# Causal attention of a hybrid decoder layer on eight cores: diagonal slots merged and interleaved, fillers placed by an account of engine time, chunks in another order in later passes

## The diff under test

The diagonal pieces 384 and 128 queries wide become one slot, so a head has `4j+3` slots instead of `4j+4`, and there are 1088 slots instead of 1152. The diagonal slots now stand between the first full ones, not at the end of the head. The chunks of passes 1 to 3 come in the order 2, 0, 3, 1, 4, 5, 6, 7; the output is written in that order of chunks. The fixed positions of the fillers are replaced by a loop over the slots that keeps an account of the time of ScalarE, TensorE and VectorE and sets a filler (at most three in a slot) where TensorE has time left by it, or where a key is due; it also chooses the bank. In the exponential's program, the wait for the values of three slots back now stands ahead of the wait for the scores. Matmul columns are the same in sum.

```diff
@@ -570,87 +570,149 @@
             return where[en][1] + 1
 
 
-        slots = [(p, j, hh, s) for p in range(4) for j in range(NSL) for hh in range(2) for s in range(4 * j + 4)]
+        def chunk_kinds(j):
+
+            diag = [("d", (2,)), ("d", (0,)), ("d", (1, 3))] if j else [("d", (0,)), ("d", (2,)), ("d", (1, 3))]
+            full = [("f", s) for s in range(4 * j)]
+            out = []
+            for s in range(max(len(full), 3)):
+                out += full[s:s + 1] + diag[s:s + 1]
+            return out
+
+        def last_slot(j):
+            return 4 * j + 2
+
+        kinds = [chunk_kinds(j) for j in range(NSL)]
+        later = [2, 0, 3, 1, 4, 5, 6, 7] if NSL == 8 else list(range(NSL))
+        chunks = [(p, j) for p in range(4) for j in (range(NSL) if p == 0 else later)]
+        cidx = {ch: m for m, ch in enumerate(chunks)}
+        slots = [(p, j, hh, s) for p, j in chunks for hh in range(2) for s in range(4 * j + 3)]
         sidx = {sl: k for k, sl in enumerate(slots)}
         NS = len(slots)
 
-        def slot_blocks(k):
+        def slot_pieces(k):
+
 
             p, j, hh, s = slots[k]
-            if s < 4 * j:
-                return [(2 * s, 0), (2 * s + 1, 0)], False
-            g = s - 4 * j
-            return [(8 * j + g, 128 * g), (8 * j + 4 + g, 128 * g)], True
+            kind, what = kinds[j][s]
+            if kind == "f":
+                return [((2 * what, 2 * what + 1), 0, 0)], False
+            at, out = 0, []
+            for g in what:
+                out.append(((8 * j + g, 8 * j + 4 + g), 128 * g, at))
+                at += 512 - 128 * g
+            return out, True
+
+        def slot_width(k):
+            return sum(512 - c0 for _, c0, _ in slot_pieces(k)[0])
 
         fill = {k: [] for k in range(-1, NS + 1)}
-        for c in range(NSL):
-            for p in range(4):
-                ent = [("kn", p, 2 * c), ("v", p, 2 * c), ("kn", p, 2 * c + 1), ("v", p, 2 * c + 1)]
-                for n, en in enumerate(ent):
-                    if p == 0 and c == 0:
-                        continue
-                    if p == 3 and c <= NSL - 3:
-                        k = sidx[(2, NSL - 1, 1, 6 + 4 * c + n)]
-                    elif p == 3:
-                        k = sidx[(3, 0, 0, 0)] + 4 * (c - NSL + 2) + n
-                    elif p >= 1 and c <= NSL // 2 - 1:
-                        k = sidx[(p - 1, NSL - 1, 1, 5 * c + 5 * n // 4 + 6)]
-                    else:
-                        first = sidx[(p, c - 1, 0, 0)]
-                        k = first + (2 * n + 1) * 8 * c // 8
-                    fill[k].append(en)
         gy_at, on_at, ob_at = {}, {}, {}
         last_piece = {}
-        cur = 50.0
-        pace = (sidx[(2, NSL - 1, 1, 0)] - 4 - cur) / (32 * NSL)
-        for j in range(NSL):
-            for n in range(32):
-                fill[int(cur)].append(("os", j, n // 8, n // 4 % 2, n % 4))
-                last_piece[("os", 4 * j + n // 8)] = int(cur)
-                cur += pace
-        cur = sidx[(3, 1, 0, 0)] + 6.0
-        pace = (NS - 2 - cur) / (32 * (NSL - 1))
-        for j in range(NSL - 1):
-            for n in range(32):
-                cur = max(cur, sidx[(3, j, 1, 4 * j + 3)] + 7.0)
-                k = int(cur)
-                i, hf, pc = n // 8, n // 4 % 2, n % 4
-                if n == 0:
-                    gy_at[k - 3] = j
-                fill[k].append(("op", j, i, hf, pc))
-                if n % 8 == 7:
-                    last_piece[("op", 4 * j + i)] = k
-                    if i % 2 == 1:
-                        on_at.setdefault(min(k + 6, NS), []).append(2 * j + i // 2)
-                        ob_at.setdefault(min(k + 8, NS), []).extend([4 * j + i - 1, 4 * j + i])
-                cur += pace
+        fb = {}
+        taken = {b: 0 for b in s_ff}
+
+        keys = []
+        users = {}
+        for k in range(NS):
+            for kbs, _, _ in slot_pieces(k)[0]:
+                for kb in kbs:
+                    users.setdefault((slots[k][0], kb // 4), []).append(k)
+        for p in range(4):
+            for t in range(2 if p == 0 else 0, 2 * NSL):
+                first = 0 if p == 0 else users[(p - 1, t)][-1]
+                due = users[(p, t)][0] - 6
+                keys.append((("kn", p, t), first, due))
+                keys.append((("v", p, t), first, due))
+        keys.sort(key=lambda en: (en[2], en[0][2], en[0][0]))
+
+        def act_units(k):
+            return slot_width(k) * 1.667 + 67.0
+
+        def pe_units(k):
+            pieces, diag = slot_pieces(k)
+            return sum(4 * (0.4167 * (512 - c0) + 2.5) + (56.0 if diag else 0.0) for _, c0, _ in pieces)
+
+        UNIT, LEAD = 216.0, 500.0
+        os_from, os_to = 44, sidx[(3, later[0], 1, 0)]
+        split = [("os", j, i, hf) for j in range(NSL) for i in range(4) for hf in range(2)]
+        split += [("op", j, i, hf) for j in range(NSL - 1) for i in range(4) for hf in range(2)]
+        n_os = 8 * NSL
+
+        def split_free(n):
+            return os_from if n < n_os else sidx[(3, later[split[n][1]], 1, last_slot(later[split[n][1]]))] + 7
+
+        cut = os_to
+        share = {}
+        for part, (lo, hi, more) in enumerate(((0, cut, 4 * n_os + len(keys) - 4), (cut, NS - 10, 4 * (len(split) - n_os) + 8))):
+            share[part] = (sum(pe_units(k) for k in range(lo, hi)) + UNIT * more) / sum(act_units(k) for k in range(lo, hi))
+        debt, at_split, at_piece, open_bank = 0.0, 0, 0, None
+        ready = {6: 0.0, 7: 0.0}
+        now, reader = 0.0, 0.0
+        norms = []
+
+        for k in range(NS):
+            p, j, hh, s = slots[k]
+            debt = min(debt + share[0 if k < cut else 1] * act_units(k) - pe_units(k), 5 * UNIT)
+            urgent = any(due <= k + 2 * n + 2 for n, (en, first, due) in enumerate(keys))
+            n_here = 0
+            reader = max(reader, now)
+            if s == last_slot(j):
+                reader += 1400.0
+                if hh == 1:
+                    norms += [k + 1, k + 2]
+            while n_here < 3 and (debt >= 0.5 * UNIT or urgent or at_split // n_os and k >= NS - 10):
+                spare = [b for b in ready if b != open_bank and (ready[b] <= now or urgent)]
+                if keys and keys[0][1] <= k and spare and (reader <= now + 1500.0 or urgent):
+                    en = keys.pop(0)[0]
+                    b = min(spare, key=lambda b: ready[b])
+                    fb[en] = (b, taken[b])
+                    taken[b] += 1
+                    reader = max(reader, now + 1300.0) + (1400.0 if en[0] == "kn" else 700.0)
+                    ready[b] = reader - LEAD
+                    fill[k].append(en)
+                    urgent = False
+                elif at_split < len(split) and (open_bank is not None or split_free(at_split) <= k and spare):
+                    if open_bank is None:
+                        open_bank = min(spare, key=lambda b: ready[b])
+                        fb[split[at_split]] = (open_bank, taken[open_bank])
+                        taken[open_bank] += 1
+                    kind, jj, i, hf = split[at_split]
+                    if kind == "op" and i == 0 and hf == 0 and at_piece == 0:
+                        gy_at[k - 3] = jj
+                    fill[k].append((kind, jj, i, hf, at_piece))
+                    at_piece += 1
+                    if at_piece == 4:
+                        reader = max(reader, now + 1300.0) + (700.0 if kind == "os" or hf == 0 else 2000.0)
+                        ready[open_bank] = reader - LEAD
+                        at_piece, open_bank = 0, None
+                        at_split += 1
+                        if hf == 1:
+                            last_piece[(kind, 4 * jj + i)] = k
+                            if kind == "op" and i % 2 == 1:
+                                on_at.setdefault(min(k + 6, NS), []).append(2 * jj + i // 2)
+                                ob_at.setdefault(min(k + 8, NS), []).extend([4 * jj + i - 1, 4 * jj + i])
+                                reader += 0.0
+                    urgent = False
+                else:
+                    break
+                debt -= UNIT
+                n_here += 1
+            for n in norms:
+                if n == k:
+                    reader += 2200.0
+            now += max(act_units(k), pe_units(k) + UNIT * n_here)
+        assert not keys and at_split == len(split), (keys, at_split)
+
         for g in range(8):
             last_piece[("op", 4 * NSL - 4 + g // 2)] = NS
+            b = (6, 7, 0, 1, 2, 3)[g % 6]
+            fb[("op", NSL - 1, g // 2, g % 2)] = (b, taken[b])
+            taken[b] += 1
         tail = [(g, pc) for g in range(6) for pc in range(3)] + [(g, 3) for g in range(6)] + [(g, pc) for g in (6, 7) for pc in range(4)]
         for g, pc in tail:
             fill[NS].append(("op", NSL - 1, g // 2, g % 2, pc))
         gy_at[NS - 4] = NSL - 1
-
-
-        fb = {}
-        taken = {b: 0 for b in s_ff}
```

(98 more changed lines are left out.)

## The program it belongs to

```python
def mla_group(q_lat, kv_lat, k_rope, positions, q_a_norm, w_q_b, kv_a_norm, w_kv_b):
    B, S, _ = q_lat.shape
    q = (rmsnorm(q_lat, q_a_norm) @ w_q_b).reshape(B, S, MLA_HEADS, MLA_NOPE + MLA_ROPE)
    q_nope, q_pe = q[..., :MLA_NOPE], rope(q[..., MLA_NOPE:], positions)
    kv = (rmsnorm(kv_lat, kv_a_norm) @ w_kv_b).reshape(B, S, MLA_HEADS, MLA_NOPE + MLA_V)
    k_nope, v = kv[..., :MLA_NOPE], kv[..., MLA_NOPE:]
    k_pe = rope(k_rope, positions)
...
        s = (jnp.einsum('bqhd,bkhd->bhqk', qn, k_nope)
             + jnp.einsum('bqhr,bkr->bhqk', qp, k_pe)).astype(jnp.float32) * scale
        mask = key_idx[None, :] <= q_idx[:, None]
        s = jnp.where(mask[None, None], s, -jnp.inf)
        p = jax.nn.softmax(s, axis=-1).astype(v.dtype)
        return jnp.einsum('bhqk,bkhd->bqhd', p, v)
...
def reference(x, positions, norm_gain, w_in, q_a_norm, w_q_b, kv_a_norm, w_kv_b,
              sinks, rel_bias, w_out, final_norm):
    for layer in range(DEPTH):
        h = rmsnorm(x, norm_gain[layer])
        proj = h @ w_in[layer]
        q_lat, kv_lat, k_rope, q_s, k_s, v_s, gate = jnp.split(proj, offs, axis=-1)
        o_a = mla_group(q_lat, kv_lat, k_rope, positions, q_a_norm[layer], w_q_b[layer],
                        kv_a_norm[layer], w_kv_b[layer])
        o_b = swa_group(q_s, k_s, v_s, positions, rel_bias, sinks[layer])
        y = jnp.concatenate([o_a, o_b], axis=-1) * jax.nn.silu(gate)
        x = x + y @ w_out[layer]
    return rmsnorm(x, final_norm)
```

## Where the time went without the edit

| | before |
|---|---|
| time, median of 3 executions | 1719.18 us (1723.66, 1719.18, 1717.41) |
| span of the profiled execution, slowest core (core 2) | 1716.1 us |
| spans of the 8 cores in it | 1704.6 to 1716.1 us |
| own time of the profiled execution | not recorded; its span lies 3.1 us under the median |
| granted TensorE clock, mean, by core | 0.979 to 0.982 |
| PE, ACT, DVE busy, share of the span | 92%, 84%, 55% |
| exponentials of the attention (L1114) | 1152 instructions, 1054.5 us |
| chain that ended last | PE 77%, DVE 9%, ACT 6% |

### Its profile

How to read it: one execution, slowest core, us unless ns; L and a number is a source line. 1 busy time by engine, 2 the same in 40 slices (tenths; PEclk the granted TensorE clock), 3 DMA queues, 4 the chain that set the end, 5 groups by cost and what they waited for, 6 DMA issues and landing times.

```text
span 1716.1 us, 27009 instructions; the slowest of 8 cores (1704.6 to 1716.1 us)
## 1 busy us (share of the span) xinstructions
PE 1573.5 (92%) x7943; PEld 699.2 (41%) x8096; DVE 950.0 (55%) x1262; ACT 1442.3 (84%) x1792; POOL 238.9 (14%) x195
## 2 busy tenths in 40 slices
PE   3899999999988999998899999899999979999994
PEld 1334444444434444443344443344444444444442
DVE  6877888988876432225443312643322477555546
ACT  3588787888768999997899999799999968999992
POOL 2034444544670000000000000000000000000000
PEclk8999999999998999999999999999999989999997
DMA  7943324422236111121221202221121104333223
GB/s 186 227 147 118 115 98 142 139 100 96 70 88 171 37 56 50 44 68 31 67 70 56 68 25 68 62 57 50 56 68 56 38 13 136 117 111 115 107 110 137
DMA packets 41947, 153.05 MB, mean 89 GB/s; under 512 B 5584, under 2 KB 6224, under 8 KB 39376
## 3 DMA queue, kind: packets, MB, share of 16 engines
q1 hardware_dynamic: 40800, 143.85, 25.8%
q0 software_dynamic: 1008, 7.47, 2.5%
HBM read 105.82 MB, written 52.95 MB: 93 GB/s over the span
## 4 chain that ended last, share of the span: by engine, by line
PE 77%; DVE 9%; ACT 6%; issue 4%; DMA 2%; POOL 0%; DVEq 0%; SPq 0%; ACTq 0%; POOLq 0%
PE psx L970 26%; PE psx L993 24%; PE psx L839 13%; PE psx L953 5%; ACT pt L1114 5%; PE psx L862 2%; PE psx L893 2%; PE psx L852 1%; DVE rc L1366 1%; PE psx L903 1%; PE psx L882 1%; DMA xt<-xt 1%; PE psx L942 1%; DVE hx L1167 1%; DVE kt L1304 1%
## 5 line engine op out<-in xcount | busy, mean ns | idle before, releaser
L1114 ACT ACTIVATE pt<-psx 128x1024 bf16<-128x1024 f32 (+3 forms) x1152 | 1054.5, 951 | 105.0 <-PE psx L970 76.5
L970 PE MATMUL psx<-qr,kt 128*128 128x512 bf16 (+3 forms) x2252 | 649.5, 362 | 37.8 <-ACT pt L1114 27.1
L993 PE MATMUL psx<-pt,vp 128*128 128x512 bf16 (+3 forms) x2262 | 637.1, 362 | 3.3 <-issue 0.2
L970 PEld LDWEIGHTS psx<-qr,kt 128*128 128x128 bf16 x2304 | 198.1, 97 | 342.2 <-issue 244.4
L993 PEld LDWEIGHTS psx<-pt,vp 128*128 128x128 bf16 x2304 | 222.2, 98 | 226.3 <-issue 3.0
L1320 DVE TENSOR_TENSOR rr<-psx,xo 128x512 f32<-128x512 f32 x128 | 88.0, 690 | 286.0 <-PE psx L953 283.8
L1460 POOL TENSOR_TENSOR ps<-px,eb 128x512 bf16<-128x512 f32 x128 | 176.8, 1400 | 165.6 <-ACT px L1083 134.7
L953 PE MATMUL psx<-wo,g 128*128 128x512 bf16 x496 | 185.9, 384 | 11.1 <-DVE g L1346 5.7
L1308 DVE CAST vp<-psx 128x512 bf16<-128x512 f32 x62 | 42.8, 691 | 150.8 <-PE psx L942 150.2
L839 PE MATMUL psx<-ho,w3g 128*128 128x512 bf16 x492 | 117.8, 381 | 1.1
L1366 DVE RECIPROCAL rc<-rc 128x256 f32<-128x256 f32 x64 | 111.9, 1749 | 2.4
(11 more groups left out here) (124 smaller groups left out, 1413.8 us busy)
## 6 DMA issues: line engine op xcount, KB each, us to landing
xt<-xt SPq DMA_DIRECT2D x15, 2048.0 KB, 9.5
xo<-x_own SPq DMA_DIRECT2D x32, 512.0 KB, 4.4
r_spill<-rr SPq DMA_DIRECT2D x32, 512.0 KB, 2.9
xo<-r_spill SPq DMA_DIRECT2D x32, 512.0 KB, 3.7
out<-ob SPq DMA_DIRECT2D x32, 512.0 KB, 2.8
q_spill<-qst SPq DMA_DIRECT2D x32, 256.0 KB, 3.5
g_spill<-sg SPq DMA_DIRECT2D x16, 512.0 KB, 4.4
qr<-q_spill SPq DMA_DIRECT2D x32, 256.0 KB, 3.9
```

What stands on the lines that cost most here:

```text
L970: m = e.matmul(PSX[k % 2][:, t * 512:t * 512 + 512 - c0], lhsT=KT[hh][:, kb * 128:(kb + 1) * 128], rhs=QR[m_ % 4][:, hh, c0:512], start=Tr ...
L993: m = e.matmul(acc[:, c0:512], lhsT=VP[:, kb, hh:hh + 2, :], rhs=PT[k % 3][:, t, 0:512 - c0], start=(s == 0 and n == 0), stop=(s == 4 * j ...
L1114: e.activation(out=PT[k % 3][:, :, 0:w], in_=PSX[k % 2][:].rearrange("p (a b) -> p a b", a=2)[:, :, 0:w], func=AF.Exp).then_inc(s_exp, 1)
```

## Forecast, written ahead of the run

The prediction took TensorE to bound the attention, with ScalarE close behind. Pass boundaries 16, diagonals 10 and last-pass fillers 3 us made 29 us off 1719, about 1690 us, range 1672 to 1708.

## On the chip

The kernel now needs 3.6% less time.

| | before | after |
|---|---|---|
| time, median | 1719.26 us | 1657.05 us (1655.37 to 1658.18) |
| ratio to before, 95% interval | | 0.9635 [0.9621, 0.9650] |
| span of the profiled core 2 | 1716.1 us | 1655.2 us (the execution took 1656.75 us) |
| exponentials of the attention | 1152, 1054.5 us | 1088, 1034.8 us |
| first to last exponential, core 2 | 519.0 to 1684.1 us | 520.2 to 1623.7 us |

The change takes 62 us off, 3.65%. The forecast was 29 us. The part before the attention and the tail are as they were; between the first and the last exponential there are 1103.5 us where there were 1165.1.

The account below looks back on a forecast made before the run.

Parts of the forecast that it names:

- Evener fillers in the last pass: In the last pass over the keys, more evenly placed fillers were to save perhaps 3 us.
- 16 us from the pass boundaries by the order of the chunks: Where passes over the keys meet, starting later passes with chunk 2 and separating small chunks was to save 16 us.
- The lower clock that the forecast hoped to win back at the last boundary: At 1360 us, where a pass ends, the granted clock of 0.91 was said to cost about 3.6 us more.
- 10 us from merged and interleaved diagonals: In the attention outside the four pass-end stretches, fewer exponentials and short slots between full ones were to save 10 us.
- the ceiling of the forecast: In ordinary attention stretches TensorE, busy 38.85 of 40 us, sets the pace; only idle time and clock can be won.
- The strongest way to the other side: In the attention, misjudged VectorE reads stall PE on key rebuilding and banks, giving 1730 us; chance of slower 0.05.

## Afterwards

### Why the prediction was wrong

**Direction and cause in words.** It said faster, by 29 us, 1690 us in a range of 1672 to 1708. It was faster by 62 us, 1657.05 us. The direction and the place (the attention alone, with the first part and the tail unchanged) were right; the forecast size was less than half of what was measured. The main cause of the 62 us is the new placement of the fillers and their PSUM banks, 43 us by itself; the new order of the two waits ahead of the exponential adds 10 to 19 us, the diagonals 7.6 us, the order of the chunks nothing.

**The main cause, which the prediction gave 3 us.** "Evener fillers in the last pass give perhaps 3 us." With only the placement and banks of the fillers new, and diagonals, chunk order and wait order as before, the kernel took 43 us less (ratio 0.9748 [0.9688, 0.9808]). This is the term that was mis-sized. Of it, 21 us lie in the last chunks of passes 0 and 1: there the keys and values of the next pass are rebuilt, all in PSUM bank 6, and each value filler there had to wait until VectorE had cast the key before it out of that bank (0.68 and 0.70 us for the two casts). When in the old kernel the output pieces between them stood elsewhere and these fillers took two banks in turn, it took 17 us less (0.9901 [0.9872, 0.9930]); with the pieces elsewhere and the one bank kept it took 0.9 us less (0.9995 [0.9985, 1.0006]); the second bank is worth 16 us. The wait list of before had a row for it, `PE psx L942 <- DVE kt L1304: 11.4, 16, 0.8` (us in total, times, longest), and the prediction did not use it. A further 9 us lie in the first two chunks of pass 3, which took 32.9 us in the old kernel and 23.7 with the new placement alone: fewer fillers stand there (11 for 17), TensorE waited 1.8 us for VectorE in place of 7.1, and the granted clock was 1.00 in place of 0.84 (a mean over time at 2.4 and at 1.2 GHz). The lower clock is 16% of 32.9 us, by estimate 5 us of TensorE's time at most. Another 13 us lie in ordinary chunks.

**16 us from the pass boundaries by the order of the chunks: the place was right, the cause was wrong.** The stalls at the boundaries did go; the last chunks of passes 0 and 1 went from 72.7 and 72.1 us to 60.7 and 60.8. But with the chunks of the later passes in the order 0 to 7 again the new kernel ran just as fast, 0.9622 [0.9560, 0.9684] of before, against 0.9635; by that interval the order is worth at most 8 us. Small chunks in a row cost nothing that these runs can show once the fillers around them are placed and banked well. The lower clock that the forecast hoped to win back at the last boundary still comes once in the new kernel, soon after that boundary: the granted clock was 0.91 from 1360 to 1400 us before and is 0.92 in the same stretch after. The prediction saw TensorE at 34.4 us busy of 40 and blamed what the diff moved there, without asking which wait ended last in that stretch.

**10 us from merged and interleaved diagonals: about right, by luck.** With the four diagonal slots put back the new kernel took 7.6 us more (0.9679 [0.9649, 0.9708] for 0.9635). The prediction priced each of the 64 exponentials saved at 170 ns, from durations of 1022 and 383 ns. But an exponential 1023 ns long is followed by the next 920 ns after its start when ScalarE is saturated; they overlap by 103 ns, which leaves 67 ns each, 4.3 us in all; the other 3 us were not split further. The Trainium skill, page "ScalarE: Activation LUTs", section "What ACT_TABLE_LOAD costs", has back-to-back ACTIVATEs overlap by about 93 ns; the trace here shows 103. That TensorE's waits for exponentials, 31.3 us with the old diagonals, fell to 3.5 us for these 7.6 us of time shows how little that list weighs. That ScalarE would have needed the time anyway is a likely reason, not a tested one.

**Not counted at all: the order of two waits.** The diff also puts the wait for the scores last ahead of the exponential, and the prediction passed over it. Each wait is an instruction of ScalarE's queue in the trace, and in the old order the second, long fulfilled, is only reached once the scores are there: 117 ns from the record of the wait for the scores to the start, where the new order has 62. These 55 ns lie in a loop. With two score buffers, the scores of slot k+2 cannot start before the exponential of slot k has ended, and the exponential of k+2 needs them. In the trace of before, at its tightest: 145 ns from the end of the exponential to the first score matmul, 216 to the second, 411 to ScalarE's record of the wait, 117 to the next exponential, 889 in sum, and 1023 for the exponential itself; 1912 ns for two slots, 956 for each, where ScalarE alone could do one in 920. The starts themselves bear it out: on core 2, of 896 full-width exponentials followed by another, 227 have the exponential two slots on start 1911 to 1913 ns after them. With the order of the waits alone changed 17 are left, and 233 stand at 1856 to 1858 ns, where before had none. The order alone took 19 us off the old kernel (0.9889 [0.9829, 0.9950]); undone in the new one it brought 10 us back (0.9691 [0.9631, 0.9751] for 0.9635). The terms overlap: 43 and 7.6 us, and 10 to 19 us for the waits, sum to 61 to 70 us where 62 were measured.

**Where the ceiling of the forecast came from.** The prediction took 38.85 us busy of 40 as a full TensorE and so saw only the boundaries to win in. A matmul of 512 columns lasts 379 ns in the trace, but a stream of them starts every 216 ns, so a stream with a hole in it of up to 163 ns has no idle time in the rows (the ends of matmuls are modelled). In a 3-slot pattern that recurs in before, starts of exponentials came 920, 991 and 1079 ns apart, 2990 ns, while its 13 matmuls need 13 times 216, 2808 ns: 6% of TensorE's time was free in a stretch that read 97% busy. One such pattern runs from 1219.53 to 1222.52 us (start us, us, engine, line, operation, count):

```profile
1219.53 0.59 PE L970 MATMUL psx<-qr,kt 128*128 128x512 bf16 x2
1219.96 0.59 PE L993 MATMUL psx<-pt,vp 128*128 128x512 bf16 x2
1220.58 0.59 PE L970 MATMUL psx<-qr,kt 128*128 128x512 bf16 x2
1221.01 0.59 PE L993 MATMUL psx<-pt,vp 128*128 128x512 bf16 x2
1221.44 0.38 PE L953 MATMUL psx<-wo,g 128*128 128x512 bf16 x1
1221.65 0.59 PE L970 MATMUL psx<-qr,kt 128*128 128x512 bf16 x2
1222.09 0.59 PE L993 MATMUL psx<-pt,vp 128*128 128x512 bf16 x2
```

The Trainium skill, page "Perfetto Trace Analysis", section "Identifying the Most-Contended Engine", calls matmul busy time no good measure of the distance to the limit, since matmuls are pipelined, and names the share of peak arithmetic reached (MFU) and the busy share of weight loads instead. The trace agrees: in ordinary stretches PE's busy time moved from 38.85 to 39.74 us of 40, 2%, and that of PEld from 17.11 to 17.76, 4%; and chunk 5 of pass 1 went from 47.3 to 44.8 us, 5%, with 226 and 222 loads, 4% more loads per us.

**The strongest way to the other side** (fillers that stall PE anew on banks, 1730 us) did not come: the waits for VectorE's casts fell.

**What stays open.** The 13 us of the new filler placement in ordinary chunks were not split further between spacing and bank, nor the 9 us at the start of pass 3 between fewer fillers, shorter waits for VectorE and the higher clock: all three were read from the traces, none was tried by itself.

### What to carry to other kernels

Ask of every stall which wait ends last, and give fillers whose results another engine has to read out two buffers in turn before moving work: a second bank for the 16 key and value fillers at the end of each of two passes was worth 16 us, the order of whole chunks nothing. When two engines run in a loop with two buffers, add up the loop (end to start, both ways) and compare it with each engine's own time; an instruction's worth of delay in it, here the order of two waits, counts every other slot. And judge a TensorE's room by matmul starts or weight loads over time, not by its busy share.

### What the runs showed of the hardware

Of two waits ahead of an exponential on ScalarE, the one written last costs least when it is the one that is late: 62 ns from ScalarE's record of that wait to the start of the exponential, against 117 ns when an already fulfilled wait stood between. With the late wait last, the other one, fulfilled early, added nothing to the 62 ns. The value hardly varied, 61 to 62 and 116 to 117 ns, in 580 to 661 exponentials on core 2 of each of the nine traces. Between the end of an exponential and the first score matmul where TensorE stood idle for it lay 144 to 146 ns, in 70 of 76 cases in the kernel before. Back-to-back exponentials of 1024 columns, 1023 ns long, started 920 ns apart.
